# A fused encoder block on eight cores: another order of the first loads and units, zeroing on GpSimd, the first scores placed earlier, and finer waits in the later stages

### What is the reference?

```python
h = rmsnorm(x, norm1_g)
p = h @ w_in
q, k, v, f_logit, u, sv, gates = jnp.split(p, splits, axis=-1)
logf = jax.nn.log_sigmoid(f_logit + b_f)
y_a = forgetting_attention(q, k, v, logf) @ w_a   # causal softmax with cumulated logf in the logits
# spatial gate: layernorm(gelu(sv)), mixed by a block-lower-triangular 128x128 matrix per group
y_b = spatial_gating(gelu(u), gelu(sv), ln_v_g, ln_v_b, w_sgu, b_sgu) @ w_b
g_a, g_b = jnp.split(gates, 2, axis=-1)
x = x + (sigmoid(g_a) * y_a + sigmoid(g_b) * y_b) @ w_o
h2 = rmsnorm(x, norm2_g)
x = x + jnp.square(jax.nn.relu(h2 @ w_up)) @ w_down
return rmsnorm(x, normf_g)
```

### Which lines change?

WSV, the gating weight, is loaded once the third quarter of the first x chunk has landed, and the second x chunk once the first half of WSV has landed; WU and the other loads are put in a new order. The units s0 to s3 run side by side in four banks, one weight slice at a time. The upper part of wsTb is zeroed by GpSimd, not VectorE. STAGE1 is a new list, with 36 warm matmuls in place of 44, at another place, and with the first group of scores ahead of q6. Scores, weighted sums, the Wo stage and the first MLP unit wait for the units or banks that they use, not for all; the output pieces of the last quarter stand between the adds of the chunk that follows.

```diff
@@ -57,11 +57,11 @@
 STAGE1 = """
-w16 x0.0 x0.1 n0 w44 x1.0 x1.1 s0 n1 x2.0 s1 s2 s3 x2.1 v0 f0 v1 r0 n2 c0 s4 c1 c2 f1 s5 bias x3.0 s6 u0 c3 u1 u2 x3.1
-s7 u3 n3 m0 x4.0 x4.1 k0 m1 f2 k1 v2 n4 u4 x5.0 m2 x5.1 u5 u6 u7 r1 n5 c4 u8 u9 s8 c5 m3 q1 u10 m4 c6 x6.0 v3 x6.1 s9
-m5 s10 n6 x7.0 x7.1 f3 v4 k5 f4 m6 n7 c7 u11 f6 s11 k6 u12 k2 f7 f5 z v5 m7 cum r2 c8 v6 off s12 c9 u13 s13 c10 k7 c11
-a0 a1 k4 a2 u14 a3 a4 s14 a5 s15 a6 a7 r3 k3 c12 m8 q0 a8 a9 m9 q6 m10 a10 a11 c13 c14 m11 u15 m12 c15 q4 m13 m14 v7
-m15
+w16 x0.0 x0.1 n0 s0 s1 s2 s3 r0 c0 x1.0 x1.1 c1 c2 w36 n1 u0 x2.0 u1 x2.1 u2 u3 s4 c3 bias n2 s5 m0 x3.0 s6 x3.1 f1 s7
+u4 n3 m1 x4.0 u5 u6 x4.1 f0 v0 u7 r1 v2 f2 n4 x5.0 m2 x5.1 v3 v1 c4 f3 n5 x6.0 x6.1 c5 m3 q1 k3 v4 n6 s8 m4 u8 u9 m5
+x7.0 x7.1 c6 s9 s10 f4 f6 n7 c7 u10 k6 v5 f5 q4 u11 f7 z s11 u12 cum r2 u13 off v7 c8 c9 s12 s13 m6 u14 a0 c10 a1 c11
+s14 s15 r3 a2 m7 v6 a3 k0 a4 a5 m8 c12 k1 a6 k7 a7 m9 k4 a8 a9 c13 q0 c14 a10 a11 c15 m10 m11 u15 k2 m12 m13 k5 score
+q6 m14 m15
 """
...
@@ -135,7 +135,15 @@
     NU = len(unit_no)
-    last_in_bank = {2 + n % 4: n for n in range(NU)}
+    def units_for(I):
+        pos = [CHUNKS.index(4 + I)]
+        need = [("q", pos[0])] + [("k", CHUNKS.index(c + h)) for c in range(I + 1) for h in (0, 4)]
+        return max(unit_no[u] for u in need) + 1
+    def v_units_for(I):
+        return max(unit_no[("v", CHUNKS.index(c + h))] for c in range(I + 1) for h in (0, 4)) + 1
@@ -234,7 +242,7 @@
         stmp_of = lambda blk: stmp[blk % 2 + (2 if blk >= 8 else 0)]
-        warmb = at("warmb", 512, BF16, OFF_PT)
+        warmb = at("warmb", 512, BF16, OFF_C0 + 23 * KB)
         bexp = at("bexp", 256, F32, OFF_PT + 6 * KB)
...
@@ -375,7 +383,7 @@
                 w.wait_ge(d_wsTb, 16)
-                w.wait_ge(v_ws, 1)
+                w.wait_ge(g_ws, 1)
                 for g in range(8):
@@ -419,8 +427,46 @@
+            def first_sv_units():
+                for kc in range(8):
+                    w.wait_ge(d_WSV[kc // 4], 16)
+                    w.wait_ge(v_h, kc + 1)
+                    for blk in range(4):
+                        ins = e.matmul(ps(unit_bank(("s", blk))), hch(4, kc, blk * 128, 128), WSV[:, kc * 512:(kc + 1) * 512], start=kc == 0, stop=kc == 7)
+                        if kc == 7:
+                            ins.then_inc(p_unit, 1)
+            def scores(k):
...
+                if p == 0:
+                    w.wait_ge(a_unit, units_for(I))
+                else:
+                    w.wait_ge(v_fill, 20 * (p - 1) + 5 * (I + 1))
+                if k < 2:
+                    w.wait_ge(v_stg, 6)
+                    w.wait_ge(a_stg, 6)
+                    w.wait_ge(a_unit, max([n for n in range(NU) if k == 1 and n % 4 < 2] + [0]) + 1)
...
             for item in stage1:
                 kind = item[0]
+                if item[0] == "s" and item[1] < 4:
+                    if item[1] == 0:
+                        first_sv_units()
+                    continue
                 if kind in "kvqus":
@@ -450,29 +496,9 @@
-            def scores(k):
...
+                elif kind == "score":
+                    w.wait_ge(d_trimaskb, 16)
+                    scores(0)
@@ -481,6 +507,10 @@
                 w.wait_ge(v_one if p == 0 else g_one, 1)
+                if p == 0:
+                    w.wait_ge(a_unit, v_units_for(I))
+                if first and r < 2:
+                    w.wait_ge(a_unit, max(n for n in range(NU) if n % 4 == 2 + r) + 1)
                 if first:
@@ -523,8 +553,6 @@
-            w.wait_ge(d_trimaskb, 16)
-            scores(0)
@@ -615,8 +643,9 @@
                     else:
-                        w.wait_ge(v_m1, 64)
-                        w.wait_ge(a_sig, 64)
+                        w.wait_ge(v_m1, 62 if n < 4 else 64)
+                        w.wait_ge(a_sig, 62 if n < 4 else 64)
                     for kc in range(8):
@@ -632,7 +661,7 @@
                     else:
-                        w.wait_ge(v_x1, 32)
+                        w.wait_ge(v_x1, 29 + fc)
                     for kc in range(8):
@@ -720,6 +749,21 @@
             e.dma_start(out=bfb[:], in_=bf_d[0:1, :].broadcast_to([128, 32])).then_inc(d_bfb, 16)
+            def exponential(k):
+                p, I, hd, blks, c0, diag, first, last = groups[k]
+                sb = 2 * (k % 2)
+                w.wait_ge(p_s, k + 1)
+                w.wait_ge(p_pv, k - 2)
+                if k == 0:
+                    w.wait_ge(p_mix, 8)
+                elif k < 3:
+                    w.wait_ge(v_uv, 8)
+                if c0 == 0:
+                    e.activation(out=PT[k % 3][:, :], in_=ps(sb, 2), func=AF.Exp, scale=0.125).then_inc(a_e, 1)
+                else:
+                    e.activation(out=PT[k % 3][:, :].rearrange("p (b c) -> p b c", c=512)[:, :, c0:512],
+                                 in_=ps(sb, 2).rearrange("p (b c) -> p b c", c=512)[:, :, c0:512], func=AF.Exp, scale=0.125).then_inc(a_e, 1)
...
@@ -867,8 +901,6 @@
             def bias():
-                w.wait_ge(d_wsTb, 16)
-                e.memset(wsTb[64:128, :].rearrange("p (g i) -> p g i", i=128)[:, :, 0:64], 0.0).then_inc(v_ws, 1)
                 w.wait_ge(p_bias, 1)
@@ -1050,12 +1082,10 @@
                     e.tensor_tensor(xsl(dc, I), ps(4 + dc % 4), xsl(dc, I), ALU.add).then_inc(v_dn, 1)
-                    if d == 27 and dc >= 1:
-                        out_piece(2, dc - 1)
-                if d == 24 or d == 25:
-                    for kc in range(8):
-                        out_piece(d - 24, kc)
-            out_piece(2, 7)
+                    if d >= 25 and dc >= 1:
+                        out_piece(d - 25, dc - 1)
+                if d >= 25:
+                    out_piece(d - 25, 7)
             for kc in range(8):
@@ -1067,15 +1097,20 @@
+            w.wait_ge(d_xq[2], 16)
+            for i in range(2):
+                load(WSV[:, i * 2048:(i + 1) * 2048], wproj_d[1, :, i * 2048:(i + 1) * 2048], d_WSV[i])
             w.wait_ge(d_x[2], 16)
             for i in range(2):
-                load(WSV[:, i * 2048:(i + 1) * 2048], wproj_d[1, :, i * 2048:(i + 1) * 2048], d_WSV[i])
+                load(WU[:, i * 2048:(i + 1) * 2048], wproj_d[0, :, i * 2048:(i + 1) * 2048], d_WU[i])
+            load(wsTb[:], wsT_d[:, :], d_wsTb)
+            w.wait_ge(d_x[4], 16)
+            load(wf[:], wf_d[:, :], d_wf)
             load(Wp[0][0][:], wpair_d[0, 0], d_Wp[0][0])
-            load(wf[:], wf_d[:, :], d_wf)
-            w.wait_ge(d_x[4], 16)
-            load(wsTb[:], wsT_d[:, :], d_wsTb)
-            for i in range(2):
-                load(WU[:, i * 2048:(i + 1) * 2048], wproj_d[0, :, i * 2048:(i + 1) * 2048], d_WU[i])
+            load(Wp[0][1][:], wpair_d[0, 1], d_Wp[0][1])
+            w.wait_ge(d_wsTb, 16)
+            e.memset(wsTb[64:128, :].rearrange("p (g i) -> p g i", i=128)[:, :, 0:64], 0.0).then_inc(g_ws, 1)
+            w.wait_ge(g_ws, 1)
@@ -1096,12 +1131,8 @@
                     if blk == 1:
-                        w.wait_ge(d_x[1], 16)
-                        load(Wp[0][1][:], wpair_d[0, 1], d_Wp[0][1])
+                        load(Wp[0][2][:], wpair_d[0, 2], d_Wp[0][2])
                         load(trimaskb[:], cst_d[:, 384:512], d_trimaskb)
-                    elif blk == 3:
-                        w.wait_ge(d_x[3], 32)
-                        load(Wp[0][2][:], wpair_d[0, 2], d_Wp[0][2])
                         load(identb[:], cst_d[:, 0:128], d_identb)
@@ -1201,15 +1232,17 @@
-            for hi in range(4):
-                xload(hi)
-            w.wait_ge(d_WSV[1], 16)
-            xload(4)
-            xload(5)
+            xload(0)
+            xload(1)
+            w.wait_ge(d_WSV[0], 16)
+            xload(2)
+            xload(3)
             e.dma_start(out=bsT[:], in_=bsgu_d[:, :]).then_inc(d_bsT, 16)
...
             w.wait_ge(d_WU[0], 16)
+            xload(4)
+            xload(5)
             xload(6)
...
             xload(8)
```

More of the change, by code:

```diff
@@ L71, in stage1_order @@
     for word in STAGE1.split():
-        if word in ("z", "cum", "off", "bias"):
+        if word in ("z", "cum", "off", "bias", "score"):
             o.append((word,))
@@ L320, in build @@
             sem("a_" + n) for n in ("sq", "ln", "rs", "unit", "et", "sp", "lnv", "rsv", "vt", "stg", "e", "sig", "sq2", "ln2", "rs2", "rl")]
-        v_eps, v_const, v_one, v_h, v_z, v_ws, v_w, v_tot, v_x, v_cs, v_hl, v_ms, v_aq, v_stg, v_bs, v_st, v_mv, v_tv, v_nm, v_sm, v_uv, v_fill, v_rc, v_y, v_ya, v_m1, v_x1, v_h2, v_dn, v_o = [
-            sem("v_" + n) for n in ("eps", "const", "one", "h", "z", "ws", "w", "tot", "x", "cs", "hl", "ms", "aq", "stg", "bs", "st", "mv", "tv", "nm", "sm", "uv", "fill", "rc", "y", "ya", "m1", "x1", "h2", "dn", "o")]
-        g_zero, g_one, g_ms, g_ak, g_vln, g_mg, g_a = [sem("g_" + n) for n in ("zero", "one", "ms", "ak", "vln", "mg", "a")]
```

(27 more changed lines are left out.)

### What does the profiler show before the change?

One profiled execution on the slowest core, in us unless ns is written; L12 is line 12 of the kernel. 1 busy time (PEld: TensorE's weight loads), 2 busy tenths in 40 slices (PEclk: granted clock), 3 DMA queues, 4 the chain that ended last, 5 costly groups with the idle time before them and its releaser, 6 DMA issues.

```text
span 1174.0 us, 22477 instructions; the slowest of 8 cores (1167.0 to 1174.0 us)
## 1 busy us (share of the span) xinstructions
PE 1123.1 (96%) x8256; PEld 591.7 (50%) x8392; DVE 468.6 (40%) x742; ACT 560.4 (48%) x741; POOL 242.3 (21%) x243
## 2 busy tenths in 40 slices
PE   7699989999999999999999999999999999999996
PEld 2445546666666665544444444444444444444442
DVE  2658653333333322152222466333344443331335
ACT  3779668878888889942222332111111111113332
POOL 0241331000000000042222003333333333333220
PEclk9899999999999999999999999999999999999999
DMA  7965013010010030065000733111111112130113
GB/s 184 224 191 150 2 27 47 3 34 2 2 34 2 2 75 9 2 118 125 1 1 1 189 108 72 37 37 36 37 36 37 37 37 42 30 67 7 72 72 144
DMA packets 20090, 68.39 MB, mean 58 GB/s; under 512 B 3200, under 2 KB 3360, under 8 KB 15776
## 3 DMA queue, kind: packets, MB, share of 16 engines
q0 software_dynamic: 6880, 31.54, 15.2%
q1 hardware_dynamic: 12816, 35.36, 9.6%
q10 hardware_dynamic: 288, 0.03, 0.0%
HBM read 89.34 MB, written 8.98 MB: 84 GB/s over the span
## 4 chain that ended last, share of the span: by engine, by line
PE 89%; DVE 3%; DMA 3%; ACT 2%; issue 2%; POOL 0%; SPq 0%; DVEq 0%; ACTq 0%; another core or an unknown queue 0%; POOLq 0%
PE pss L638 19%; PE pss L657 18%; PE pss L471 10%; PE pss L349 6%; PE pss L491 6%; PE pss L346 5%; PE pss L622 4%; PE pss L589 4%; PE pss L584 4%; PE pss L549 2%; PE pss L544 2%; PE pss L373 2%; PE pss L515 2%; PE pss L365 2%; DMA xbuf<-xown 1%
## 5 line engine op out<-in xcount | busy, mean ns | idle before, releaser
L1052 DVE TENSOR_TENSOR x1T<-pss,x1T 128x512 f32<-128x512 f32 x224 | 153.5, 690 | 233.0 <-PE pss L657 207.9
L779 ACT ACTIVATE PT<-pss 128x1024 bf16<-128x1024 f32 x224 | 225.2, 1024 | 35.8 <-PE pss L491 21.7
L657 PE MATMUL pss<-aT,fdn 128*128 128x512 bf16 x1004 | 224.8, 379 | 4.0 <-DVE x1T L1052 2.9
L638 PE MATMUL pss<-h2T,fup 128*128 128x512 bf16 x1004 | 224.4, 379 | 2.8 <-DVE x1T L1040 1.7
L822 ACT ACTIVATE rl<-pss 128x512 f32<-128x512 f32 x128 | 76.5, 598 | 308.3 <-PE pss L638 295.7
L1168 POOL TENSOR_TENSOR aT<-rl 128x512 bf16<-128x512 f32 x128 | 134.1, 1048 | 264.9 <-ACT rl L822 264.9
L657 PEld LDWEIGHTS pss<-aT,fdn 128*128 128x128 bf16 x1024 | 99.9, 98 | 124.5 <-issue 4.3
L638 PEld LDWEIGHTS pss<-h2T,fup 128*128 128x128 bf16 x1024 | 100.3, 98 | 122.6 <-issue 2.2
L491 PEld LDWEIGHTS pss<-V,PT 128*128 128x128 bf16 x2176 | 104.0, 97 | 54.8 <-issue 2.6
L491 PE MATMUL pss<-V,PT 128*128 128x65 bf16 x2176 | 118.6, 194 | 2.0 <-DVE yaT L994 2.0
L471 PE MATMUL pss<-QA,KA 86*128 86x512 bf16 (+3 forms) x320 | 85.2, 347 | 3.2 <-ACT PT L779 2.4
(11 more groups left out here) (152 smaller groups left out, 1199.6 us busy)
## 6 DMA issues: line engine op xcount, KB each, us to landing
xbuf<-xprev SPq DMA_DIRECT2D x8, 1024.0 KB, 7.3
xres<-xown SPq DMA_DIRECT2D x32, 256.0 KB, 5.0
fup<-w_up POOLq DMA_DIRECT2D x8, 1024.0 KB, 8.2
fdn<-w_down POOLq DMA_DIRECT2D x8, 1024.0 KB, 8.1
out<-ostg SPq DMA_DIRECT2D x32, 256.0 KB, 2.1
xbuf<-xown SPq DMA_DIRECT2D x6, 1024.0 KB, 14.1
Wb<-wmrg POOLq DMA_DIRECT2D x8, 768.0 KB, 14.1
Wp<-wpair POOLq DMA_DIRECT2D x12, 256.0 KB, 7.8
```

The costliest lines, as they stand in the source:

```text
L638: ins = e.matmul(ps(fc), fup[e8 % 2][:, kc * 512 + fc * 128:kc * 512 + (fc + 1) * 128], h2T[:, kc * T + I * 512:kc * T + (I + 1) * 512], s ...
L657: ins = e.matmul(ps(4 + dc % 4), fdn[e8 % 2][:, fc * 1024 + dc * 128:fc * 1024 + (dc + 1) * 128], aT[n % 4][:, fc * 512:(fc + 1) * 512], s ...
L779: e.activation(out=PT[k % 3][:, :], in_=ps(sb, 2), func=AF.Exp, scale=0.125).then_inc(a_e, 1)
L1052: e.tensor_tensor(xsl(dc, I), ps(4 + dc % 4), xsl(dc, I), ALU.add).then_inc(v_dn, 1)
```

### How long did it take before?

| what | value |
|---|---|
| median of 3 runs | 1176.04 us (1175.28 to 1378.97) |
| profiled execution, its own time | 1175.58 us |
| its span on the slowest core | 1174.0 us (1167.0 to 1174.0 over the cores) |
| TensorE (PE) busy | 1123.1 us, 96% |
| ScalarE (ACT) busy | 560.4 us, 48% |
| VectorE (DVE) busy | 468.6 us, 40% |
| GpSimd (POOL) busy | 242.3 us, 21% |

### Faster or slower?

The edit hardly moved the run time (-0.44%).

The changed kernel takes 1171.3 us in the median against 1176.2 us before, a ratio of 0.9956 with a 95% interval of 0.9939 to 0.9973: by the ratio 5.2 us less (0.44% of 1176.2), where 13 us were forecast. In some executions the cores of one die run at a lower granted clock (0.92 to 0.94 in one of the changed kernel that took 1231.65 us), and the ratios leave such executions out. The profiled execution took 1170.8 us, its slowest core (core 1) 1169.1 us, and the eight cores 1161.4 to 1169.1 us.

The account below looks back on a forecast made before the run. The prediction took TensorE, busy for 96% of the span, to bound the kernel, with the change acting where it is not busy. Its terms summed as 8 + 1.5 + 2.5 + 1 = 13 us, so 1163 us, range 1154 to 1173.

Parts of the forecast that it names:

- Most of the zeroing's wait and of the slow matmuls behind it goes, I count 8 us: First stage from 38 us: of TensorE's 9.3 us wait for zeroing wsTb and 1.6 us at lower clock, 8 us goes.
- give some back: First stage: ScalarE, evicting the units between squares, can return part of 9.3 + 1.6 us; hence 8 us counted.
- No net gain by 38 us: First stage's start: gating units run some 6 us earlier, but the second x comes later, so nothing is gained by 38 us.
- First scores ahead hide 1.5 us of the wait for PT: At L471: first scores ahead of the last projection hide about 1.5 of the 1.8 us wait for PT.
- 2.5 for the output pieces: At L657: output pieces between the adds free the banks, saving 2.5 of 2.9 us.
- 1 for the waits bank by bank: At L638: waiting bank by bank takes away some 1 of the 1.7 us.
- The danger that was named: First stage: later x chunks queue behind both weights, TensorE's clock drops, some 10 us lost instead of 8 gained; about 1181 us.

### Why was the prediction wrong?

The time of 1171.3 us lies within the range of 1154 to 1173, but the gain is 5.2 us where 13 were forecast. The main cause: the new order of the first stage makes a stall of its own, on ScalarE, that costs 6 to 7 us and so gives back what the first stage would have gained. Centering the third block (c2) stands in ScalarE's order ahead of the norm of the second x chunk. It needs a buffer that GpSimd frees, and GpSimd stands until 46.3 us in front of a load, waiting for the first half of the third x chunk. ScalarE is idle for 6.1 to 9.0 us on every core, and with it the norm, h of the second chunk, and the evictions that TensorE needs. With c2 moved behind the next gating unit the kernel took 1164.3 us (ratio to before 0.9900, 0.9887 to 0.9914); with the list untouched and GpSimd's product put ahead of its wait it took 1164.5 us (0.9907, 0.9891 to 0.9922). Two edits at the two ends of one wait, and each gives 6 to 7 us.

The row that shows the engine being held is the ScalarE row at 50.14 us, idle for 8.84 us "<-POOL vln", with the norm at 50.86 behind it, although the sums that this norm reads were done at 42.6. The Trainium skill's page "PSUM — Partial Sum Buffer", section "Engine vs sequencer instructions", says that the queues of ScalarE, VectorE and GpSimd are strict FIFO; this trace agrees: ScalarE's norm could have run for the last 7.5 of its 8.84 idle us, and GpSimd's product for the first block (c0), whose input was ready at 37.0, for the last 9.4 of its 17.28.

Point by point:

- "Most of the zeroing's wait and of the slow matmuls behind it goes, I count 8 us" is the step that failed (the zeroing is that of the upper part of wsTb, for which TensorE waited 9.3 us). The wait itself went, but the first stage gained nothing that the runs can tell: before and after reach the first ya unit, the end of attention, at 505.1 us, median of the cores. The forecast knew that ScalarE could "give some back" and put no price on it, and it never asked on what ScalarE would wait in the new order: GpSimd's wait for the third chunk stood ahead of its first product before the change, too, but there that half chunk landed at 36.3 us and ScalarE came to c0 only at 47.4. The change lets it land at 46.3 us and puts c0, c1 and c2 ahead of the second norm, so that a wait which had cost nothing came onto the path. With the stall taken out, attention ends at 499.4 us, 5.7 us earlier than before; so the term would have been too high even then, and what kept the rest of it back stays open. The zeroing on GpSimd alone, in the old order, gave 4.4 us (1170.9 us, ratio 0.9963, 0.9951 to 0.9974) of a wait of 9.3, since TensorE next met a weight that had not landed (2.2 to 4.8 us over the eight cores) and, on most of them, units not yet evicted.
- "No net gain by 38 us" was right, if anything too hopeful. The first gating matmuls did come earlier (19.76 us after, 27.47 before, in the two profiles). But in the profile after, TensorE waits 5.0 us for the first weight, runs 36 warm matmuls from 28.15 to 36.1, and then waits 2.9 us more for the squares of the second chunk, so that its sums start at 38.94 us, where before the change they started at 30.80. That wait isn't the load's: GpSimd's wait for the first half of that chunk ends at 27.5 us, and ScalarE begins the squares only at 36.90, since the new list puts c0 ahead of them.
- "First scores ahead hide 1.5 us of the wait for PT" was wrong by what it added. The wait for PT fell from 1.8 to 0.2 us, but the scores now stand ahead of the work that covered the DMA of the decay rows, and TensorE waits 2.1 to 3.0 us for it, which the forecast had left out. With the scores put back to the end of the list the kernel took 1170.7 us, the same as with them early.
- The later stages were forecast at 3.5 us, 2.5 for the output pieces and 1 for the waits bank by bank. The mechanism was right and the size too small: from the first ya unit to the last down projection the time fell from 652.1 to 646.6 us, that is 5.5. Of this 1.3 us lie between the first ya and the first Wo unit, which the forecast left out (TensorE waited 1.2 us there for the last merges), 1.9 up to the first MLP unit, and 2.3 behind it. These parts alone, on the kernel before, took 1171.0 us (ratio 0.9953, 0.9938 to 0.9969): the whole measured gain.
- The danger that was named, later chunks queued behind both weights, has its part: the first half of the third chunk lands at 46.3 us in place of 36.3, and it is what GpSimd waits for. It isn't the main cause by itself: with every load where the change put it, moving c2 alone gave 6 to 7 us. What the new order of the loads is worth alone wasn't tried.

With the stall out, the change gives 11.8 us by the ratio of 0.9900, near the 13 us of the sum, but that nearness is luck, for the terms are others: at the milestones the cores' medians show 5.7 us up to the end of attention (9.5 were forecast for the zeroing and the scores) and 5.7 more up to the last down projection (3.5 were forecast).

### What carries over to other kernels?

When a diff rewrites the order of the work, follow each engine's new order on its own and ask of every item that waits on another engine what stands ahead of its releaser there: here a load that waits for data stood ahead of a 1.3 us product on GpSimd, held ScalarE for 6 to 9 us and cost the kernel 6 to 7 us. A wait of 9 us that a change removes is worth only the time to the next thing that is late: here 4.4 us of it came through when it was removed alone. And when work is put earlier, look at what its inputs wait for, not only at what its output was late for.

### What did the runs show of the hardware?

Behind short waits at the seam between the first stage and attention, TensorE's clock fell on some cores and not on others. In the kernel after, TensorE waits 2.1 to 3.0 us there for the decay rows. On six of the eight cores the eight matmuls that follow took 3.2 to 3.6 us, a good part of them at the lower of the two levels (1.2 and 2.4 GHz); on two they took 1.9 us, behind waits of 2.5 and 2.1 us. With the scores put back to the end of the list, every core waits 1.8 us at that seam. On core 7 the granted clock was 0.66 from 170 to 175 us, a mean of the two levels, and on four cores it stayed at 1.00. So such a gap can cost up to 1.7 us beyond its own length (3.62 us against 1.9), and its length alone doesn't tell on which core.

The cores, which run the same program, differ early and stay apart. In the trace of the kernel after, core 7 reaches the bias sums at 52.5 us and ends at 1161.4, and core 2 reaches them at 58.9 and ends at 1168.8. By then 6.4 us of the 7.7 us are there by which the ends of the cores differ.
